# Projection streams: neighbouring units interleaved product by product, half a unit apart

## What was changed

Where the stream splits its own activations (`split_x` is None), the first half of unit u (4 chunks, 12 products) is interleaved product by product with the second half of unit u-1, in another bank. Unit 0 begins alone and the last unit ends alone. `unit_done` of a unit comes with the last product of the step that opens the next unit. The side work of TensorE in the stream goes by the last complete unit. The streams with `split_x` keep their order.

```diff
--- before.py
+++ after.py
@@ -409,14 +409,32 @@
                 fill(k, pe, 10, 0)
             elif split_x is None:
                 fill(k, pe, 4, 0)
+            def chunk(u, i):
+                c, j = unit_of[u]
+                n, m, t0, nt = outs[c]
+                t = j * KD + i
+                slot = (first + u) % SPLIT
+                cols = slice(i * m, (i + 1) * m)
+                if u == 0 and split_x is None:
+                    pe.wait_ge(s.x_low, t + 1)
+                for n_pass, (w, xx) in enumerate(((k.w_high, high), (k.w_high, low), (k.w_low, high))):
+                    yield pe.matmul(k.bank[c % outs_banks][0:m, 0:nt], w[:, slot, cols], xx[:, t, t0:t0 + nt],
+                                    start=(t == 0 and n_pass == 0), stop=(t == KT - 1 and n_pass == 2))
+
+            def part(u, chunks):
+                for i in chunks:
+                    yield from chunk(u, i)
+
+            half = KD // 2
+            skewed = split_x is None
+            open_unit = None
             for u, (c, j) in enumerate(unit_of):
                 n, m, t0, nt = outs[c]
+                if 0 < u < together:
+                    continue
                 if j == 0 and c >= outs_banks:
                     pe.wait_ge(s.took, c - outs_banks + 1)
                 pe.wait_ge(k.low_made, count(first + u))
-                slot = (first + u) % SPLIT
-                if 0 < u < together:
-                    continue
                 if u == 0 and together > 1:
                     for v in range(1, together):
                         pe.wait_ge(k.low_made, count(first + v))
@@ -432,15 +450,22 @@
                     for end in ends:
                         end.then_inc(k.unit_done, 1)
                     continue
-                for i in range(min(KD, KT - j * KD)):
-                    t = j * KD + i
-                    if u == 0 and split_x is None:
-                        pe.wait_ge(s.x_low, t + 1)
-                    cols = slice(i * m, (i + 1) * m)
-                    for n_pass, (w, xx) in enumerate(((k.w_high, high), (k.w_high, low), (k.w_low, high))):
-                        last = pe.matmul(k.bank[c % outs_banks][0:m, 0:nt], w[:, slot, cols], xx[:, t, t0:t0 + nt],
-                                         start=(t == 0 and n_pass == 0), stop=(t == KT - 1 and n_pass == 2))
-                last.then_inc(k.unit_done, 1)
+                if skewed:
+
+                    begun = part(u, range(half))
+                    if open_unit is not None:
+                        for ending in part(open_unit, range(half, KD)):
+                            next(begun)
+                            last = ending
+                        last.then_inc(k.unit_done, 1)
+                    for _ in begun:
+                        pass
+                    open_unit = u
+                else:
+                    for last in part(u, range(min(KD, KT - j * KD))):
+                        pass
+                    last.then_inc(k.unit_done, 1)
+                complete = u - 1 if skewed else u
                 if gain is not None and u == 2:
                     pe.wait_ge(s.added, KD - 1)
                     pe.matmul(total_bank, k.ones, total[:, :], start=True, stop=True).then_inc(s.sum, 1)
@@ -449,7 +474,11 @@
                         pe.wait_ge(s.logged, 1)
                     steps = Steps(pe_side(pe, s))
                 if u > LAG:
-                    steps.run(before(u))
+                    steps.run(before(complete))
+            if open_unit is not None:
+                for last in part(open_unit, range(half, KD)):
+                    pass
+                last.then_inc(k.unit_done, 1)
             if steps is not None:
                 steps.finish()
             pe.wait_ge(s.took, len(outs) - 2)
```

## The computation

```python
def swiglu(h, w_gate_up, w_down):
    gu = h @ w_gate_up
    gt, up = gu[..., :D_FF], gu[..., D_FF:]
    return ((jax.nn.silu(gt) * up) @ w_down).astype(h.dtype)
...
    for i in range(DEPTH_2):
        y = rmsnorm(h, norm_mix[i])
        if kind == 0:
            mix = fox_mixer(...)      # y @ w_in, attention, o @ w_out
        elif kind == 1:
            mix = gla_mixer(...)
        else:
            mix = gdn_mixer(...)
        h = h + mix
        h = h + swiglu(rmsnorm(h, norm_ffn[i]), w_gate_up[i], w_down[i])
```

## Baseline

| | before |
|---|---|
| time, median of 3 runs | 4479.35 us (4478.97 to 4479.88) |
| span of the profiled execution | 4482.5 us |
| TensorE busy (PE), weight loads (PEld) | 3804.0 us (85%), 2766.0 us (62%) |
| VectorE, ScalarE, GpSimd busy | 2803.6 us (63%), 1843.6 us (41%), 908.3 us (20%) |
| L441, the products of the streams, with `x_high` or `x_low` | 3 groups of 3464, mean 302 to 307 ns |
| TensorE idle before those groups | 11.4 us, 7.2 us of it until `w_low` of L511 |
| ScalarE idle before its casts at L468 | 859.6 us, 818.0 us of it until L441 |

### Profiler output for the unedited kernel

The page is one execution under the profiler, slowest core; times in us unless marked ns, Lnnn a source line. Parts: engine busy times, 40 slices in busy tenths (PEclk is TensorE's granted clock), DMA queues, the critical chain, the costliest instruction groups (busy, mean ns, idle before and its releaser), DMA issues. The chain is left out here.

```text
span 4482.5 us, 59931 instructions
## 1 busy us (share of the span) xinstructions
PE 3804.0 (85%) x22147; PEld 2766.0 (62%) x22147; DVE 2803.6 (63%) x5912; ACT 1843.6 (41%) x4238; POOL 908.3 (20%) x862
## 2 busy tenths in 40 slices
PE   7978977777777777888777777899989998999999
PEld 5867632332332322588422322889989988998899
DVE  4465566666766665576766764566566574665565
ACT  5353233333333333554333333554435363444553
POOL 0011144444444444001444443000010002000000
PEclk9999999999999999999999999999999999999999
DMA  5274499999999999433999998425525550354254
GB/s 200 89 269 169 172 421 421 419 418 413 412 420 415 408 422 417 152 99 109 383 421 421 415 418 350 129 80 178 162 81 157 160 155 30 99 166 150 86 172 149
DMA packets 205749, 1143.85 MB, mean 255 GB/s; under 512 B 24064, under 2 KB 25600, under 8 KB 106640
## 3 DMA queue, kind: packets, MB, share of 16 engines
q0 software_dynamic: 110592, 805.36, 43.4%
q1 hardware_dynamic: 94864, 334.65, 23.5%
HBM read 1138.87 MB, written 1.05 MB: 254 GB/s over the span
## 5 line engine op out<-in xcount | busy, mean ns | idle before, releaser
L1588 PE MATMUL bank<-rows,diag 128*128 128x512 f32 x2304 | 1092.5, 619 | 363.6 <-ACT diag L1647 363.4
L441 PE MATMUL bank<-x_high,w_high 128*128 128x272 f32 (+3 forms) x3464 | 1064.6, 307 | 11.4 <-DVE w_low L511 7.2
L1588 PEld LDWEIGHTS bank<-rows,diag 128*128 128x128 f32 x2304 | 427.3, 195 | 1021.5 <-ACT diag L1647 579.8
L441 PE MATMUL bank<-x_high,w_low 128*128 128x272 f32 (+3 forms) x3464 | 1048.8, 303 | 0.0
L441 PE MATMUL bank<-x_low,w_high 128*128 128x272 f32 (+3 forms) x3464 | 1046.1, 302 | 0.0
L1694 DVE CUSTOM_DVE_ANT_0 junk<-rows,hT 128x1024 f32<-128x1024 f32 x576 | 705.6, 1225 | 408.3 <-DMA rows<-in_peer_uv,expert 404.5
L468 ACT CAST w_high<-ring 128x1024 fp32r<-128x1024 f32 (+2 forms) x541 | 554.4, 1029 | 859.6 <-PE bank L441 818.0
L511 DVE TENSOR_TENSOR w_low<-ring,w_high 128x1024 fp32r<-128x1024 f32 (+2 forms) x541 | 647.1, 1198 | 344.4 <-ACT w_high L468 343.0
L1544 POOL DMA_INDIRECT rows<-in_peer_uv,expert x576 | 610.0, 1059 | 1091.3 <-PE bank L1588 811.5
L441 PEld LDWEIGHTS bank<-x_high,w_high 128*128 128x128 f32 (+1 forms) x3464 | 655.5, 189 | 41.3 <-DVE w_low L511 10.6
L441 PEld LDWEIGHTS bank<-x_low,w_high 128*128 128x128 f32 (+1 forms) x3464 | 656.4, 189 | 20.8
(11 more groups left out here) (432 smaller groups left out, 4174.7 us busy)
## 6 DMA issues: line engine op xcount, KB each, us to landing
ring<-in_w_gate_up SPq DMA_DIRECT2D x176, 512.0 KB, 3.7
ring<-in_w_mod SPq DMA_DIRECT2D x80, 512.0 KB, 6.5
ring<-in_w_in SPq DMA_DIRECT2D x64, 512.0 KB, 3.6
ring<-in_fox_w_in SPq DMA_DIRECT2D x64, 512.0 KB, 3.6
ring<-in_w_down SPq DMA_DIRECT2D x64, 512.0 KB, 3.5
ring<-in_peer_wq SPq DMA_DIRECT2D x32, 512.0 KB, 3.6
ring<-in_gdn_w_in SPq DMA_DIRECT2D x32, 512.0 KB, 3.7
ring<-in_w_down SPq DMA_DIRECT2D x32, 384.0 KB, 3.6
```

The lines of the kernel that those rows point to most:

```text
L441: last = pe.matmul(k.bank[c % outs_banks][0:m, 0:nt], w[:, slot, cols], xx[:, t, t0:t0 + nt], start=(t == 0 and n_pass == 0), stop=(t == K ...
L1588: last = pe.matmul(k.bank[2 * (i % 2) + half][:, :], diag[:, n % 4, :], slot(n)[:, D + half * 512:D + (half + 1) * 512], start=(e == 0), s ...
```

## Expected

TensorE was taken to stream products without gaps at a fixed pace, so only the slots' hand-over moves: 13 us at gain stream starts plus 14 at ends less 7 saved at starts, +20 us, giving 4498 us, range 4474 to 4520.

## On the chip

Run time went up by 0.63%.

| | before | after |
|---|---|---|
| time, median of 4 runs each | 4479.61 us (4478.97 to 4483.63) | 4507.49 us (4506.56 to 4514.35) |
| ratio after to before | | 1.0063, 95% interval 1.0049 to 1.0077 |
| span of the profiled execution | 4482.5 us | 4506.3 us |

The account below looks back on a forecast made before the run.

Parts of the forecast that it names:

- Alternating banks saves nothing: In the streams' products at L441, a change of bank saves nothing that shows: 0.120 us a product either way.
- The pace stays: In the streams, products were expected to keep following each other at 0.120 us each after the change.
- The feared case: Alternating after every product hides half of 0.02 us in 10,400 products: 100 us saved, 4380 us; any faster outcome got 0.13.
- The loss at the start of the gain streams: Unit 3's low part, held by the norm's sums, comes late; TensorE loses about 1.6 us in eight streams, 13 us.
- The saving at the starts: Unit 0 at first waits for four chunks of activations alone: 0.4 us saved in 18 streams, 7 us.
- The ends: VectorE makes a next-stream unit before taking the last bank, about 0.9 us later in some 16 streams: 14 us.
- In the middle of a stream it just fits: Mid-stream, making a unit takes 2.7 us against about 3.0 us available, 0.3 us to spare, so no loss.

## Looking back

### Why the prediction was right

Forecast were 4498 us, within 4474 to 4520, and slower as the likeliest side; measured 4507.5 us, +28 us where +20 was forecast. The main cause of the slowdown is that TensorE asks for each unit of weights half a unit earlier, above all at the starts of streams, where the unit isn't made yet. With the early demand alone, whole units in their old order, the kernel took 4501.4 us, 21 us over the kernel before. The second cause is that it gives the slot back half a unit later: two kernels without interleaving that differ in that alone lie 10 us apart by their profiled executions (some 16 by the medians). That the two simply add up was not tested; less the 6.5 us of faster products they make 25 to 31 us, which fits the measured 28.

- **"Alternating banks saves nothing" held.** It was read from a stretch where the bank already changed after every third product at the same 0.120 us a product. After the change 256 columns still take 0.1200 us. "The pace stays" missed a small thing: 272 columns went from 0.1262 to 0.1251 us in most of their streams, 6.5 us less over the kernel. With the halves of one unit interleaved in a single bank the pace was 0.1251 as well and the kernel took 4475.0 against 4481.6 us, so the bank isn't the reason. The feared case, 100 us saved by alternating, was nowhere near.
- **The loss at the start of the gain streams held in kind, but was sized too large.** These are the eight streams whose input is normalized. Forecast was a loss of 1.6 us in each of eight, 13 us, because VectorE adds the norm's squares before it makes unit 3, which TensorE now wants after 2.5 units. The pause measured 1.5 to 1.6 us, as forecast, but 0.45 us of TensorE's time for the norm's sum fall into it that the kernel before also spent, so the eight starts lost 9.7 us. With whole units up to unit 4 these pauses were gone.
- **The saving at the starts failed, and in two streams the sign was wrong.** The forecast took 0.4 us off in each of 18 streams, 7 us, because unit 0 would wait for only half of its activations before TensorE went on. That waiting didn't change: ahead of the products that are now interleaved TensorE waited 3.8 us for the activations in both kernels. What counts is that unit 1 is wanted after 12 products instead of 24: this cost 4.1 us in the first block's first w_out stream (2.3 us idle, then a stretch mostly at 1.2 GHz) and 1.8 us in its second. The early demand alone gave the same 4.2 and 1.9 us.
- **The ends held in kind, and 14 us was too much.** Forecast was 0.9 us at 16 ends, because VectorE makes a unit for the next stream before it takes the last bank. At the four gate_up streams it is 0.64 to 0.72 us at the end, and 0.60 to 0.67 us ahead of them, 5.1 us in eight places. With four slots for made weights instead of three, in both kernels, the same unit is made earlier and the delay is gone: 2.83 us from the last product to the down stream, as before. Over all stages 8.9 us were lost between streams, but the largest other piece, 4.1 us, also appeared with the early demand alone, so it is scatter.
- **"In the middle of a stream it just fits" failed outside gate_up.** The forecast compared 2.7 us for the making of a unit with the 3.0 us of one unit of products, read from gate_up, and there it does fit. In gdn_in VectorE has side work in front of the low part, at one place four convolution steps of 1.85 us together, and TensorE waits at every second unit: 3.8 us more than before over the stream. The second w_in stream, where VectorE also has other work in between, lost 5.3 us in its middle. With four slots the interleaving lengthened gdn_in by 1.8 instead of 5.1 us and that w_in stream not at all.

So the direction came from the right mechanism, and that the size came out so near is partly luck, as misses cancel: 9 us of waits in mid-stream and 6 us in w_out starts not foreseen, 7 us of savings at the starts that didn't show, against 6.5 us of faster pace not foreseen, 3 us too much for gain starts and at least 5 for ends, and 3.5 us of scatter.

Not settled: why the order of the chunks matters at 272 columns and not at 256 or 512, and there not in the gdn_in and down streams, which had 3.01 us for 24 products from the start; that was measured, not explained.

### What to carry to other kernels

When a reordering keeps two pieces of work open, count the buffers: each slot is held longer and the next one is wanted earlier, so the time to refill shrinks from both sides. Check it where a stream starts and ends and where the refilling engine has other work in its queue, not only in the steady middle. And look at where an in-order engine issues small dependent side work: one unit later is a change of one line here and gave 22 us, more than any order of the products that was tried; with the halves of each unit interleaved as well the kernel takes 4442.2 us, 0.8% under the kernel before.

### What the runs showed of the hardware

- In the gate_up streams 24 products of 272 columns in plain chunk order take 3.03 us; with chunks t and t+4 alternating, by product or by three, in one bank or two, 3.00 us. The down streams of the same 272 columns take 3.01 us in plain order, so the slower pace doesn't belong to the width and order alone. With 256 columns it is 2.88 us and with 512 columns 5.44 us per 24, in either order.
- A pause of 2.27 us was followed by a stretch with a mean granted clock of 0.60 over 4 us, in which products of 512 columns took 0.43 us instead of 0.23. The stream became 4.15 us longer, nearly twice the pause.
- In one execution of the kernel with interleaving from unit 4 the mean granted clock was 0.555 and the time 6236 us, against 4490 to 4503 us in the others at 0.973 to 0.977. What lowered it isn't known.
